# Where in the GpSimd queue the memory tokens of cross attention are loaded

## The chip, the cores and the metric

The kernel runs on one core of one Trainium2 chip. The metric is the device time of one execution in microseconds (us), the median of several executions. The engines of the core are named as the profile names them: PE (matrix products), DVE (vector), ACT (scalar, with activation functions), POOL (GpSimd) and SP, which here only issues loads of weights. DMA queue q1 carries what SP issues, q0 what POOL issues, q10 what ACT issues.

## The reference

One step of a two-layer decoder trunk, for a prompt of 256 tokens and 8 sample tokens that share the weights. Each layer does, with x of width 1024:

```
x += 0.5 * SwiGLU_1(norm(x))
x += TokenMixer(norm(x))        # layer 0: SSD and retention, layer 1: mLSTM
x += CrossAttn(norm(x), memory K/V)
x += 0.5 * SwiGLU_2(norm(x))

mem_kv: k, v = split(rmsnorm(mem_prompt, norm_mem[layer]) @ w_xkv[layer])    # 256 memory tokens
cross_attn: q = norm(x) @ w_xq; softmax(q k / 16) v @ w_xo                   # 4 heads of 256
```

The prompt attends to keys and values made from `mem_prompt`, 256 tokens of 1024 floats (1 MB). Each of the 8 samples attends to its own cached keys and values, 256 x 1024 floats each (1 MB of keys and 1 MB of values per sample and layer).

## The kernel before

All 264 tokens are kept feature by token in SBUF: 128 partitions, 8 tiles of 264 columns. A weight matrix passes through a ring of four slots (`raw`). A chunk of 1 MB is loaded by SP as two DMAs of 512 KB (L205), split by ACT into a high part (`whi`, L212) and by DVE into a low part (`wlo`, L218), and PE then makes three products for each tile (high by high, high by low, low by high, L264 to L266). SP loads chunk c when PE has finished chunk c-4. ACT and DVE split chunk c in the step in which the results of chunk c-2 are taken out of PSUM (`LEAD` is 2). In the class `Linear`, method `both`, a step first splits the later chunk and then evicts, unless the projection is marked `late`. So on ACT and on DVE, each of which works strictly in order, the eviction of chunk c-2 stands behind the split of chunk c.

The output projection of the mixer is such a projection with a residual (`residual`). In layer 0 it has two halves of 8 chunks each, in layer 1 it has 4 chunks. For each chunk, DVE adds the result to x (L408), ACT makes the high part of the next input (`xnh`, L398), DVE the low part (`xnl`, L387), and POOL squares x and adds the squares (L431, L433). The next projection, with `w_xq`, starts with its first chunk taken tile by tile (`kwise`, L244 to L246): for each of the 8 input tiles PE waits until DVE has written that tile's `xnl`.

Behind that first chunk stand, on PE, the statistics of x (`XStat`, two matrix products with ones, L557 and L558) and then `mem_turn`: 16 transposes of the memory tokens `mtok` in four groups of four (L596), each group into a PSUM bank of 512 columns. Two banks take turns. DVE copies groups one and three to `mT` (L616), ACT groups two and four (L614), and a group may only be written when the copy of the group two before it is done. On DVE, the work ahead of the first of these copies is fixed by the order of the stages: the reciprocal of the statistics (L562), then the eviction of the first `w_xq` chunk (`xq`, L450), then the copy.

On POOL's queue, `EarlyKeys` (L2205) stands ahead of the projection (in layer 0 of its second half): it waits until its buffers are free (in layer 0 for the last step of retention's sample rows, in layer 1 until the stores of the mLSTM states have landed), then loads the first four blocks of cached keys, 512 KB each (`load_k`, L2193). Behind it come the projection's squares. Behind these, `Load` in `cross` (L2221) waits until the projection's results are evicted, loads `mtok` with one DMA of 1 MB (L2225) and then key blocks 4 to 7. The semaphore `mem_in` tells PE that `mtok` has landed.

Of the kernel before, what the change touches and what calls it, by code (L numbers as in the profile page):

```python
# [20 lines left out]
P = 128  # L21
# [20 lines left out]
def build(nc, A, O):  # L42
    with ExitStack() as ctx:
# [99 lines left out]
        class Stage:  # L143
# [4 lines left out]
            def pool(S, e): pass  # L148
# [26 lines left out]
        class Linear(Stage):  # L175


            def __init__(S, W, n, kt, tiles, parts, rhs, ready=None, act=None, dve=None, cpu=1, cols=T, turned=False, per=0, kwise=None, pool=None, hooks=None, early=False, ahead=None, straight=False, mid=None, kready=None, late=False):
                S.W, S.n, S.kt, S.tiles, S.parts, S.rhs = W, n, kt, tiles, parts, rhs
                S.ready, S.eact, S.edve, S.cpu, S.cols, S.turned, S.per = ready, act, dve, cpu, cols, turned, per  # L180
                S.c0, S.use0 = tot["chunk"], tot["use"]
                tot["chunk"] += n
                tot["use"] += n // cpu
                S.straight = straight
                S.kready = kready or {}
                S.mid = mid or {}
                S.late = late
                S.ahead = ahead or {}
                S.early = early
                S.kwise, S.epool, S.hooks = kwise, pool, hooks or {}  # L190
                S.next = None
                if linears:
                    linears[-1].next = S
                linears.append(S)
                stages.append(S)
# [175 lines left out]
        def residual(W, n, kt, tiles, parts, rhs, scale, gcol, ready=None, cpu=1, hooks=None, by_token=False, kwise=None, final=None, kready=None):  # L371
# [43 lines left out]
            def pool(S, e):  # L415
# [3 lines left out]
                def add(i, r):  # L419
# [13 lines left out]
                    e.tensor_tensor(acc[:, at, :], acc[:, at, :], sq[:, at, :], ALU.add).then_inc(acc_done, 1)  # L433
                walk(e, S.n, add, first=max([0] + [l + 1 for l in S.hooks]) if cpu == 2 else 0)
            return Linear(W, n, kt, tiles, parts, rhs, ready=ready, act=act, dve=dve, cpu=cpu, pool=pool, hooks=hooks, straight=True, kwise=kwise, kready=kready)

        def copy_out(dst, scale=1.0, n=T):
# [173 lines left out]
        def mv(e, par, out, src, scale=None):  # L611

            if par == 0:
                return nc.scalar.activation(out, src, ACT.Copy, **({} if scale is None else dict(scale=scale)))  # L614
            if scale is None:
                return e.tensor_copy(out, src)  # L616
            return e.tensor_scalar(out, src, scale, None, ALU.mult)
# [309 lines left out]
        def mixer_ab():  # L927
# [1228 lines left out]
            def add_y(e, l, par, use):  # L2156
# [12 lines left out]
        X = {n: sem_of("x_" + n) for n in ("mem_in", "score", "nmax", "exp", "prob", "pv", "oh", "ol", "qb", "kused", "smax", "sexp", "sprob",  # L2169
                                           "spv", "soh", "sol", "pm", "ost", "spo")}  # L2170
# [3 lines left out]
        xbuf = None  # L2174
# [17 lines left out]
        def load_k(e, layer, u):  # L2192
            e.dma_start(xbuf["kc"][u // 4 % 2][:, u % 4, :], A["cache_mem_k"][layer, u // 2, (u % 2) * P:(u % 2 + 1) * P].rearrange("p h d -> p (h d)")).then_inc(kc_in[u % KR], 16)  # L2193

        class EarlyKeys(Stage):
# [8 lines left out]

            def pool(S, e):  # L2205
                S.free(e)
                for u in range(4):
                    load_k(e, S.layer, u)

        def cross(layer):  # L2210

            B = type("B", (), xbuf)
# [7 lines left out]
            class Load(Stage):  # L2220
                def pool(S, e):  # L2221
                    region_free(e)
                    for q, n in kept:
                        e.wait_ge(q, n)
                    e.dma_start(B.mtok[:, :, :], A["mem_prompt"].rearrange("o (b p) d -> p (o b) d", p=P)).then_inc(X["mem_in"], 16)  # L2225
                    for u in range(4, KR):
                        load_k(e, layer, u)

# [83 lines left out]
            def v_out(e, l, par, use):  # L2312
                e.tensor_copy(B.Vt[:, :, bass.ds(l * 256, 256)], psum[:, 2 * par:2 * par + 2, 0:256]).then_inc(bank_free, 1)
            k_turn = behind(lambda: Turn([([(B.Kf[:, k0 + q, b * P:(b + 1) * P], P, P, q * P) for q in range(4)],
                lambda e, bank, par, b=b, k0=k0: mv(e, par, B.Kt[:, b, k0 * P:(k0 + 4) * P], bank)) for b in range(2) for k0 in (0, 4)], ready=k_out))
# [955 lines left out]
        @block.gpsimd  # L3271
        def _(pool):
            for s in stages:
                s.pool(pool)
# [51 lines left out]
```

## Time and profile before

| what | us |
|---|---|
| median of three runs | 1845.1 |
| the three runs | 1844.95, 1845.1, 1847.37 |
| the profiled execution, its time | 1847.39 |
| the profiled execution, its span | 1845.4 |
| PE busy in the span | 1724.8 |
| DVE busy in the span | 1255.1 |
| ACT busy in the span | 848.8 |

The span reaches from the first to the last instruction of the profiled execution; 2.0 us of that execution's time lie outside it. All times of rows are us from the span's start. Cross attention begins at about 749 in layer 0 and at about 1485 in layer 1. A row of the timeline gives the start, the duration, the engine, the line and what it writes and reads; in brackets stands how long the engine had been idle before it, and what it had been waiting for. Where rows are merged, "x16" counts the instructions. The mean granted TensorE clock over the span is 0.971 of full speed.

### The profile page before, as it was taken

Reading aid. Unit: us, or ns where it says so; the run is one execution under the profiler, and the core shown is the slowest. Engines: PE = TensorE matmul, PEld = TensorE weight load, DVE = VectorE, ACT = ScalarE, POOL = GpSimd, SP = SyncE. Lnnn points to the kernel's source line nnn. Section 1 sums busy time; section 2 is a strip of 40 time slices with the busy share of each in tenths; the row PEclk is TensorE's granted clock in tenths of the full one; section 3 lists DMA queues with packets and bytes.
Section 4 is the critical chain, followed back from the end, with each engine's and each line's share of the span. In section 5 each row is a group of like instructions: output and inputs, shape, how many; then the busy total and the mean of one; then the engine's idle time right before and its main releaser. Section 6 shows DMA issues by size and latency. Waiting matters only on the chain.

```text
span 1845.4 us, 34017 instructions
## 1 busy us (share of the span) xinstructions
PE 1724.8 (93%) x13610; PEld 1634.5 (89%) x13610; DVE 1255.1 (68%) x2260; ACT 848.8 (46%) x1156; POOL 251.6 (14%) x353
## 2 busy tenths in 40 slices
PE   7999989898998899989999999999997898999998
PEld 7999989887886689877999999999886887799997
DVE  5765677787576654594677777777656778577764
ACT  5433445364336533433455555444534542344443
POOL 1001100200111112120300121002311122020011
PEclk9999989999999899999999999999999998999999
DMA  8665745445586585586698788889734568578884
GB/s 228 181 173 161 213 129 156 130 126 153 158 250 205 174 272 182 205 310 215 180 255 252 227 254 250 268 249 277 232 103 153 180 233 321 181 206 247 268 274 149
DMA packets 470522, 386.58 MB, mean 209 GB/s; under 512 B 15401, under 2 KB 436549, under 8 KB 470341
## 3 DMA queue, kind: packets, MB, share of 16 engines
q1 hardware_dynamic: 409904, 254.87, 47.4%
q0 software_dynamic: 27200, 97.11, 15.3%
q10 hardware_dynamic: 33280, 32.65, 5.2%
q8 instruction: 99, 1.62, 0.4%
q14 instruction: 39, 0.32, 0.1%
HBM read 346.12 MB, written 38.66 MB: 209 GB/s over the span
## 4 chain that ended last, share of the span: by engine, by line
PE 62%; DVE 15%; ACT 14%; issue 6%; DMA 3%; POOL 0%; ACTq 0%; SPq 0%; DVEq 0%; POOLq 0%
PE psum L264 16%; PE psum L265 16%; PE psum L266 16%; ACT whi L212 5%; DVE wlo L218 5%; ACT late L1819 2%; DVE late L1828 2%; DVE kc L2300 1%; PE psum L596 1%; PE psum L485 1%; PE psum L831 1%; PE psum L2376 1%; DMA raw<-in_w_xkv 1%; PE psum L2471 1%; PE psum L1627 1%
## 5 line engine op out<-in xcount | busy, mean ns | idle before, releaser
L218 DVE TENSOR_TENSOR wlo<-raw,whi 128x2048 fp32r<-128x2048 f32 (+2 forms) x261 | 553.1, 2120 | 267.4 <-ACT whi L212 266.8
L264 PE MATMUL psum<-xnh,whi 128*128 128x264 f32 x2328 | 676.0, 290 | 12.3 <-DVE ht L851 6.9
L265 PE MATMUL psum<-xnl,whi 128*128 128x264 f32 x2328 | 667.4, 287 | 0.0
L266 PE MATMUL psum<-xnh,wlo 128*128 128x264 f32 x2328 | 666.2, 286 | 0.0
L212 ACT ACTIVATE whi<-raw 128x2048 fp32r<-128x2048 f32 (+2 forms) x261 | 461.0, 1768 | 120.0 <-DMA raw<-in_w_xkv 51.4
L264 PEld LDWEIGHTS psum<-xnh,whi 128*128 128x128 f32 x2328 | 446.7, 192 | 24.1 <-issue 22.6
L265 PEld LDWEIGHTS psum<-xnl,whi 128*128 128x128 f32 x2328 | 446.8, 192 | 1.1
L266 PEld LDWEIGHTS psum<-xnh,wlo 128*128 128x128 f32 x2328 | 444.3, 191 | 0.0
L264 PE MATMUL psum<-Hh,whi 128*128 128x264 f32 x704 | 201.6, 286 | 1.6 <-DVE late L1828 1.6
L266 PE MATMUL psum<-Hh,wlo 128*128 128x264 f32 x704 | 200.6, 285 | 0.0
L265 PE MATMUL psum<-Hl,whi 128*128 128x264 f32 x704 | 200.3, 285 | 0.0
L844 ACT ACTIVATE sg<-sg 128x264 f32<-128x264 f32 x88 | 37.4, 425 | 246.9 <-DVE sg L848 246.8
L264 PEld LDWEIGHTS psum<-Hh,whi 128*128 128x128 f32 x704 | 133.0, 189 | 2.0 <-DVE late L1828 1.8
L265 PEld LDWEIGHTS psum<-Hl,whi 128*128 128x128 f32 x704 | 133.2, 189 | 0.4
L266 PEld LDWEIGHTS psum<-Hh,wlo 128*128 128x128 f32 x704 | 133.5, 190 | 0.0
L398 ACT ACTIVATE xnh<-x,g 128x264 fp32r<-128x264 f32 x56 | 27.6, 514 | 148.2 <-DVE x L406 74.9
L431 POOL TENSOR_TENSOR sq<-x 128x264 f32<-128x264 f32 (+2 forms) x52 | 42.4, 815 | 292.7 <-DVE x L406 193.6
L851 DVE TENSOR_TENSOR ht<-sg,psum 128x264 f32<-128x264 f32 x88 | 37.8, 430 | 52.7 <-ACT sg L844 52.7
L1770 POOL DMA_DIRECT2D late<-in_state_ret x32 | 23.3, 729 | 251.7 <-PE psum L831 251.7
L1884 DVE SCALAR_TENSOR_TENSOR late<-psum,keep_k,late 128x512 f32<-128x512 f32 x64 | 45.0, 745 | 8.4 <-ACT late L1875 8.2
L848 DVE TENSOR_TENSOR sg<-psum,rstd 128x264 f32<-128x264 f32 x88 | 37.7, 428 | 15.9 <-PE psum L266 15.6
L433 POOL TENSOR_TENSOR acc<-acc,sq 128x264 f32<-128x264 f32 (+1 forms) x52 | 47.1, 907 | 4.1
(589 smaller groups left out, 2906.6 us busy)
## 6 DMA issues: line engine op xcount, KB each, us to landing
raw<-in_w_ffn_in SPq DMA_DIRECT2D x176, 512.0 KB, 5.2
raw<-in_w_in_ab SPq DMA_DIRECT2D x88, 512.0 KB, 4.6
raw<-in_w_ffn_out SPq DMA_DIRECT2D x64, 384.0 KB, 4.6
out<-late ACTq DMA_DIRECT2D x48, 512.0 KB, 5.2
raw<-in_w_ffn_out SPq DMA_DIRECT2D x64, 320.0 KB, 3.4
sb<-in_state_ret POOLq DMA_DIRECT2D x32, 512.0 KB, 5.7
raw<-in_w_out_ab SPq DMA_DIRECT2D x32, 512.0 KB, 5.1
kc<-in_cache_mem_k POOLq DMA_DIRECT2D x32, 512.0 KB, 6.5
```

The source lines that it names most:

```text
L212: nc.scalar.activation(whi[:, c % SLOTS, 0:m], raw[:, c % SLOTS, 0:m], ACT.Copy).then_inc(hi_done, 1)
L218: nc.vector.tensor_tensor(wlo[:, c % SLOTS, 0:m], raw[:, c % SLOTS, 0:m], whi[:, c % SLOTS, 0:m].bitcast(F32), ALU.subtract).then_inc(lo_d ...
L264: e.matmul(out, a, hi[:, kk, 0:S.cols], start=first, stop=False)
L265: e.matmul(out, a, lo[:, kk, 0:S.cols], start=False, stop=False)
L266: m = e.matmul(out, b, hi[:, kk, 0:S.cols], start=False, stop=final)
L431: e.tensor_tensor(sq[:, at, :], xs, xs, ALU.mult).then_inc(xs_ready, 1)
L433: e.tensor_tensor(acc[:, at, :], acc[:, at, :], sq[:, at, :], ALU.add).then_inc(acc_done, 1)
L844: nc.scalar.activation(sg[:, par, :], sg[:, par, :], ACT.Silu).then_inc(gate_ready, 1)
L848: e.tensor_tensor(sg[:, par, :], psum[:, 2 * par, 0:T], rstd1[:, 0, :], ALU.mult).then_inc(gate_scaled, 1)
L851: e.tensor_tensor(ht[:, par, :], sg[:, par, :], psum[:, 2 * par + 1, 0:T], ALU.mult).then_inc(bank_free, 1)
L1819: ins = nc.scalar.activation(v, v, ACT.Copy, scale=keep_d[:, 8 * (n % 2) + j, n // 2:n // 2 + 1])
L1884: ins = e.scalar_tensor_tensor(out=v, in0=psum[:, S.banks[n % 2], :], scalar=keep_k[:, 2 * h + d, b:b + 1], in1=v, op0=ALU.mult, op1=ALU.add)
```

## The change

The load of `mtok` is taken out of `Load` in `cross` and put into `EarlyKeys`, in front of the first four key blocks and behind the wait that these already had. It is the same DMA, on the same queue, with the same semaphore, in both layers. Nothing else changes.

```diff
             def pool(S, e):
                 S.free(e)
+                e.dma_start(xbuf["mtok"][:, :, :], A["mem_prompt"].rearrange("o (b p) d -> p (o b) d", p=P)).then_inc(X["mem_in"], 16)
                 for u in range(4):
                     load_k(e, S.layer, u)
...
                     region_free(e)
                     for q, n in kept:
                         e.wait_ge(q, n)
-                    e.dma_start(B.mtok[:, :, :], A["mem_prompt"].rearrange("o (b p) d -> p (o b) d", p=P)).then_inc(X["mem_in"], 16)
                     for u in range(4, KR):
                         load_k(e, layer, u)
```

## Rows read from the trace of the kernel before

**Rows 1.** Page, part 4: the chain that ended last, shares by engine.

```profile
PE 62%; DVE 15%; ACT 14%; issue 6%; DMA 3%; POOL 0%; ACTq 0%; SPq 0%; DVEq 0%; POOLq 0%
```

**Rows 2.** Timeline of PE at the transposes of mtok, layers 0 and 1.

```profile
758.00 3.41 PE L596 MATMUL psum<-ident,mtok 128*128 128x128 f32 x16 [2.49 <-DMA mtok<-in_mem_prompt]
...
1496.80 1.09 PE L596 MATMUL psum<-ident,mtok 128*128 128x128 f32 x8 [2.59 <-DMA mtok<-in_mem_prompt]
1498.24 1.09 PE L596 MATMUL psum<-ident,mtok 128*128 128x128 f32 x8 [0.35 <-DVE mT L616]
```

**Rows 3.** Timeline of DVE ahead of the first copy of mtok, layer 0.

```profile
756.05 1.80 DVE L562 RECIPROCAL rstd<-rstd 128x264 f32<-128x264 f32 x1 [2.03 <-ACT rstd L567]
757.89 0.71 DVE L450 SCALAR_TENSOR_TENSOR xq<-psum,rstd 128x528 f32<-128x528 f32 x1
758.69 0.69 DVE L616 COPY mT<-psum 128x512 f32<-128x512 f32 x1
```

**Rows 4.** Timeline of DVE at the same place, layer 1.

```profile
1496.60 0.71 DVE L450 SCALAR_TENSOR_TENSOR xq<-psum,rstd 128x528 f32<-128x528 f32 x1
1497.49 0.69 DVE L616 COPY mT<-psum 128x512 f32<-128x512 f32 x1 [0.19 <-PE psum L596]
```

**Rows 5.** Timeline of POOL around the output projection of layer 1.

```profile
1467.05 2.16 POOL L2193 DMA_DIRECT2D kc<-in_cache_mem_k  x4 [36.73 <-DMA out<-ccb]
...
1470.90 1.06 POOL L431 TENSOR_TENSOR sq<-x 128x528 f32<-128x528 f32 x1 [1.14 <-DVE x L408]
...
1491.19 0.77 POOL L2225 DMA_DIRECT2D mtok<-in_mem_prompt  x1
```

**Rows 6.** Chain that ended last, in order of time, layer 1: start us, us, what.

```profile
1468.57 9.23 DMA raw<-in_w_xq
1477.82 1.93 ACT whi L212
1479.78 2.29 DVE wlo L218
1482.07 0.63 DVE x L408
...
1483.70 1.81 ACT whi L212
1485.54 2.29 DVE wlo L218
1487.84 0.63 DVE x L408
```

**Rows 7.** Timeline of PE, first w_xq chunk of layer 1, fifth input tile.

```profile
1488.91 0.39 PE L244 MATMUL psum<-xnh,whi 128*128 128x264 f32 x1 [0.48 <-DVE xnl L387]
```

**Rows 8.** DMA issues from 1466, 1479 and 1493: count, KB each, median us to landing.

```profile
raw<-in_w_xq SPq DMA_DIRECT2D x2, 512.0 KB, 8.7
...
raw<-in_w_xq SPq DMA_DIRECT2D x2, 512.0 KB, 4.2
...
raw<-in_w_xkv SPq DMA_DIRECT2D x2, 512.0 KB, 11.7
```

**Rows 9.** Page, part 3: queue, packets, MB, share of 16 engines.

```profile
q1 hardware_dynamic: 409904, 254.87, 47.4%
q0 software_dynamic: 27200, 97.11, 15.3%
```

**Rows 10.** Timeline of DVE in the output projection of layer 0, third eviction.

```profile
719.84 0.43 DVE L408 SCALAR_TENSOR_TENSOR x<-psum,x 128x264 f32<-128x264 f32 x1 [0.62 <-PE psum L266]
```

**Rows 11.** Timeline of ACT: the first w_xkv chunk of layer 1.

```profile
1506.16 1.92 ACT L212 ACTIVATE whi<-raw 128x2048 fp32r<-128x2048 f32 x1 [4.39 <-DMA raw<-in_w_xkv]
```

**Rows 12.** Windows of 3 us behind stalls of PE (PEclk: granted clock).

```profile
758.00:761.00 3.00, 2.88 (x16) 2.48 (x17) 1.70 (x3) 0.60 (x1) 0.00 (x0) 0.62 1.03 406
...
1496.80:1499.80 3.00, 2.65 (x22) 2.42 (x23) 1.89 (x3) 1.03 (x2) 0.00 (x0) 1.00 1.03 411
...
1562.65:1565.65 3.00, 3.00 (x7) 2.46 (x8) 0.76 (x3) 0.70 (x3) 0.00 (x0) 0.50 1.04 395
```

## The prediction

> **What bounds the kernel now.** I read the page first: the chain that ended last is PE for 62% of the span, with DVE and ACT taking most of the rest [rows 1]. So PE's stalls count, but where PE is fed by DVE and ACT, their order counts as much. Then I went to the place of the change, the timeline of PE at the transposes of `mtok`. PE stands idle there 2.49 us in layer 0 and 2.59 us in layer 1, and the trace names the load of `mtok` as what ended the wait [rows 2]. That is 5.1 us, the most that this change could win by taking the wait away. Third, I read DVE's timeline at the same moment, since two PSUM banks take turns and the third group of transposes may only start when DVE has copied the first [rows 3, 4]. Fourth, I read POOL's timeline and the landing times of the loads where the transfer goes to [rows 5, 8], and the chain in order of time there [rows 6]. The reader is to see two things: the wait that is removed has a second wait right behind it, and the place that `mtok` moves to is one where a load already ends a wait of the chain.
>
> **Removed: the wait for mtok, layer 0.** With `mtok` there, PE makes the first two groups (8 transposes, 1.09 us at full clock [rows 2]) right behind the statistics and then stops, as both banks are full. The third group needs DVE's copy of the first. DVE's order is reciprocal, eviction of `xq`, copy: 756.05 + 1.80, then 757.89 + 0.71 = 758.60, and the copy starts at 758.69 without any idle time before it [rows 3]. DVE is busy up to 758.60 whatever PE does, because the reciprocal hangs on the statistics and not on `mtok`. So the copy could start at most 0.1 us sooner, and the third group with it. Of the 2.49 us, 2.4 stay, now under the name of DVE. I take 0.
>
> **The same, layer 1.** The eviction ends at 1496.60 + 0.71 = 1497.31, the copy starts at 1497.49 after 0.19 us of waiting for PE [rows 4]. Taking the wait for `mtok` away moves the copy, and with it the third group, 0.2 us forward. Gain 0.2.
>
> **Added on POOL's queue.** The instruction that issues `mtok` takes 0.77 us [rows 5]. In its new place it delays the four key loads, the clearing of the accumulator and the first square behind them. The square stood idle for 1.14 us waiting for DVE [rows 5], so 0.77 is hidden in layer 1; without that cover it would be paid at most once, 0.77. The key blocks are read only in the sample scores, behind all of `w_xq`. There is no new wait: `mtok` stands behind one that the keys had. On the old place the squares are done before, and key blocks 4 to 7 go out 0.77 us sooner, which no stage waits for: 0. Nothing changes on SP's queue by itself.
>
> **Added to the DMA engines, layer 0.** 1 MB more is in flight at the start of the projection's second half. Its weight chunks are asked for four chunks ahead, and are split two chunks before PE needs them. DVE still waits 0.62 us for PE at the third eviction [rows 10], and behind that there are five more chunks, each of which could catch up. A chunk that lands 2 or 3 us late is split late, but before PE asks for it. I take 0; the nearest row that could speak for a loss is the one of layer 1 below, with 2.5.
>
> **Added to the DMA engines, layer 1.** Here is the price. POOL issues four key blocks at 1467.05 [rows 5], and about a microsecond later SP issues the first `w_xq` chunk. It takes 8.7 us to land there; the same load issued at 1479, with no keys beside it, takes 4.2 [rows 8]. So 2048 KB in front of it cost 4.5 us, 2.25 for each 1024 KB. `mtok` is 1024 KB more in front: 2.25 to 2.5 (2.5 if the later half counts, 9.23 against 4.2 [rows 6, 8]). A lower bound is 0, if the chunk gets its share of the engines in any case. For the upper bound the trace has the very pattern of the changed kernel, `mtok`, four key blocks, then a weight chunk, at 1491, where `w_xkv` takes 11.7 us to land [rows 8]. Counted from POOL's first issue to the split that waits for the chunk, that is 1506.16 - 1491.19 = 15.0 us [rows 5, 11] against 1477.82 - 1467.05 = 10.8 [rows 5, 6], so 4.2. I take 2.5, the row of the same transfer in the same place.
>
> Does that delay reach the end? The chain in order of time runs through exactly this load: it lands at 1477.8, ACT's split starts at 1477.82, DVE's at 1479.78, the eviction at 1482.07 (it stands behind the split on DVE), then ACT's `xnh`, the next split at 1483.70 and 1485.54, the last eviction at 1487.84 [rows 6], each starting as the one before it ends. PE at that time is starved by this chain: it waits 0.48 us for the fifth tile of `xnl` [rows 7]. The chunk's landing has no slack, and no other work covers it. So the whole 2.5 us go into the end, and PE waits some 3 us at the fifth tile.
>
> **The clock.** Six stalls of over 2 us stand in the two cross attentions. In the 3 us behind them the granted clock was 0.62, 1.00, 0.50, 1.00, 0.55 and 0.50 (the first, the fourth and the last are shown) [rows 12], so in four of six it was at or near the lower level (1.2 instead of 2.4 GHz). A fall costs, by the same transposes in both layers, 3.41 - 2 x 1.09 = 1.2 us [rows 2]. The stall at the fifth tile is new. Behind it PE is paced by DVE in part, so I put half of that on the path, 0.6 (bounds 0 and 1.2). The stalls at the transposes exist before and after. In layer 0 the clock is low already and can only win (0 to 1.2), in layer 1 it is full and can only lose (0 to 1.2). I take both as they are.
>
> **What moving mtok frees.** At 1491 the first `w_xkv` chunk has 1 MB less in front of it and lands some 2 us sooner. ACT had waited 4.39 us for it [rows 11], but PE reads it only behind the rest of `w_xq`, and the chain there is PE's own products. 0.
>
> **The sum.** 0 (layer 0) - 0.2 + 2.5 + 0.6 = +2.9 us. Against the profiled execution that is a span of 1845.4 + 2.9 = 1848.3. That execution took 1847.39, 2.3 more than the median of the runs, and the runs themselves spread by 2.4, so I add the difference to the median: 1845.1 + 2.9 = 1848.0.
>
> **The rivals.**
> A, the forecast: the `w_xq` chunk lands 2.5 us later, 1848.0. For it speaks that the same load is already slowed by the same queue; against it only that the price is scaled up from one pair of rows.
> B, the same with more of it: the landing goes by the pattern at 1491 (4.2), or the clock falls also at the transposes of layer 1 (1.2). That is -0.2 + 4.2 + 0.6 = +4.6 or -0.2 + 2.5 + 0.6 + 1.2 = +4.1, about 1849.4; with both +5.8, 1850.9. It decides when the fall or the later landing adds over 0.8 to A.
> C, even turns: the two queues share the engines by bytes, so that a chunk of 1 MB is slowed by at most 1 MB of others, and the 2 MB of keys have done that in full. Then `mtok` adds nothing and only -0.2 is left: 1844.9, or 1843.7 if the clock of layer 0 holds as well (-1.2). Against it: 1 MB of others would then have cost 2.25, but the chunk lost 4.5 [rows 8].
> D, the whole wait goes: 1845.1 - 5.1 = 1840.0. It needs DVE to be free earlier, and rows 3 show it busy.
>
> The Trainium skill bears on C. DMA: Bandwidth & Descriptors (Queues, rings and completion order) says that an engine goes round the queues that have work and takes a whole packet from each. This case's packets are 97.11 MB / 27200 = 3.6 KB on POOL's queue and 254.87 MB / 409904 = 0.6 KB on SP's [rows 9]. By that rule POOL's bytes go about six to one ahead, the whole of `mtok` would pass in front of the chunk, and the result is A's; were packets alike in size, it would be C's 1844.9. The measured 8.7 against 4.2 agrees with the uneven share.
>
> **How the numbers follow.** A 0.40, B 0.35, C 0.20, D 0.05. A difference of 0.2% is 3.7 us, about what a measurement of this kernel can tell from no change. A and C lie within it, so same is 0.60; B lies above, slower 0.35; D below, faster 0.05. The range reaches from C with its clock (1843.7, taken as 1843.9) to B with both of its costs (1850.9); it leaves out D and the tails of B and C.
>
> **What would show it.** In the profile after: transposes of `mtok` that start right behind the statistics in both layers, 8 of them, and then PE waiting 2.5 to 3 us for DVE's `mT` copy (right), or 16 in a row (D). In layer 1 the first `w_xq` chunk landing 11 or more us after issue, ACT's split waiting over 2 us for it, and the last eviction of the projection at about 1490 instead of 1487.8 (right), or a landing of 8.7 to 9 again (C). The prediction is wrong in its main step if that landing does not move, and wrong in size if the clock behind the new stall decides more than 0.6.

## The result, and the profile after

The changed kernel is slower by 4.5 us: 1849.55 us against 1845.03, ratio 1.0022 with a 95% interval of 1.0013 to 1.0031. A difference of 0.2% is 3.7 us, so the interval (2.4 to 5.7 us) has that bound inside it. The span of its profiled execution is 1846.7 us, 1.3 more than that of the kernel before. These two spans alone mislead: up to the place of the change the later profile was already 2.0 us ahead (at the sample rows of retention in layer 0, 687.2 against 689.2), for reasons older than the change. So stages are compared below, each from its own start.

| stretch (PE's and SP's rows) | before | after | difference |
|---|---|---|---|
| layer 0, from the sample rows of retention (L2046) to the first sample scores (L831) | 104.16 | 104.03 | -0.1 |
| layer 1, from SP's issue of the first `w_xq` chunk to the statistics (L557) | 25.00 | 29.08 | +4.1 |
| from there to the first sample scores (L831) | 33.26 | 34.56 | +1.3 |
| from there to the statistics behind cross attention (L557) | 114.17 | 111.64 | -2.5 |

First, the transposes. In the timeline of PE of the changed kernel, first layer 0, then layer 1, the eight transposes of the first two groups now run right behind the statistics, with no wait for a DMA:

```profile
753.36 1.04 PE L596 MATMUL psum<-ident,mtok 128*128 128x128 f32 x8
757.27 1.97 PE L596 MATMUL psum<-ident,mtok 128*128 128x128 f32 x8 [2.88 <-DVE mT L616]
...
1496.33 1.04 PE L596 MATMUL psum<-ident,mtok 128*128 128x128 f32 x8
1500.24 1.46 PE L596 MATMUL psum<-ident,mtok 128*128 128x128 f32 x8 [2.88 <-DVE mT L616]
```

Then PE stands idle for 2.88 us again in each layer. It was 2.49 and 2.59 [rows 2], and it has a new name: DVE's copy of the first group. The timeline of DVE in layer 0 shows what that copy stands behind:

```profile
754.07 1.80 DVE L562 RECIPROCAL rstd<-rstd 128x264 f32<-128x264 f32 x1 [2.04 <-ACT rstd L567]
755.91 0.71 DVE L450 SCALAR_TENSOR_TENSOR xq<-psum,rstd 128x528 f32<-128x528 f32 x1
756.53 0.68 DVE L616 COPY mT<-psum 128x512 f32<-128x512 f32 x1
```

The reciprocal, the eviction and the copy follow each other as before [rows 3], without a gap.

Second, the chain in order of time in layer 1 (start us, us, what). The load that heads it has grown from 9.23 to 13.21 us [rows 6], and all that hangs on it moved along, one piece behind the other:

```profile
1466.76 13.21 DMA raw<-in_w_xq
1479.99 1.93 ACT whi L212
1481.94 2.29 DVE wlo L218
1484.23 0.63 DVE x L408
...
1485.87 1.82 ACT whi L212
1487.71 2.29 DVE wlo L218
1490.00 0.62 DVE x L408
```

The timelines of ACT and PE there: ACT waits 4.21 us for the chunk where it had waited 0.22, and PE waits 3.00 us for the fifth tile of `xnl` where it had waited 0.48 [rows 7]. ACT's row before stands first, then the rows after:

```profile
1477.82 1.92 ACT L212 ACTIVATE whi<-raw 128x2048 fp32r<-128x2048 f32 x1 [0.22 <-DMA raw<-in_w_xq]
...
1479.99 1.92 ACT L212 ACTIVATE whi<-raw 128x2048 fp32r<-128x2048 f32 x1 [4.21 <-DMA raw<-in_w_xq]
...
1491.08 0.59 PE L244 MATMUL psum<-xnh,whi 128*128 128x264 f32 x1 [3.00 <-DVE xnl L387]
```

The list of DMA issues of that stretch (count, KB each, median us to landing) has 12.0 us for that chunk, against 8.7 [rows 8]. It is a median over the two halves of 512 KB. The chain above follows the later half, which ACT has to wait for:

```profile
raw<-in_w_xq SPq DMA_DIRECT2D x2, 512.0 KB, 12.0
```

Third, the clock. The windows behind the two stalls of layer 1 (the share behind the five engines' columns is PEclk) show it low behind each of them. Behind the transposes it had been 1.00 in layer 1 [rows 12]:

```profile
1491.00:1495.40 4.40, 4.32 (x24) 4.33 (x25) 4.40 (x5) 3.72 (x4) 4.32 (x6) 0.66 0.17 41
1500.20:1503.00 2.80, 2.76 (x15) 2.77 (x16) 0.69 (x1) 1.26 (x2) 0.00 (x0) 0.61 1.07 375
```

### The profile page after: what moved, and what is told of

Its sections match the earlier page's. It is cut to its first block, busy times and chain, and to the rows that moved or that the text cites. A ratio compares the mean times of both kernels' runs of the same rounds, so it can differ in the third digit from the quotient of the medians.

```text
span 1846.7 us, 34017 instructions
## 1 busy us (share of the span) xinstructions
PE 1722.9 (93%) x13610; PEld 1633.8 (88%) x13610; DVE 1254.8 (68%) x2260; ACT 848.4 (46%) x1156; POOL 251.1 (14%) x353
## 4 chain that ended last, share of the span: by engine, by line
PE 61%; DVE 17%; ACT 13%; issue 5%; DMA 2%; ACTq 0%; POOL 0%; SPq 0%; DVEq 0%; POOLq 0%
PE psum L264 16%; PE psum L265 16%; PE psum L266 16%; DVE wlo L218 6%; ACT whi L212 5%; DVE kc L2300 2%; ACT late L1819 2%; DVE late L1828 2%; PE psum L485 1%; PE psum L596 1%; PE psum L2376 1%; PE psum L2471 1%; PE psum L831 1%; PE psum L1627 1%; DMA raw<-in_w_xq 1%
```

## The experiments

The theory: the loss is made in layer 1 alone, by the first `w_xq` chunk that lands later because `mtok` is in front of it; the wait that was removed at the transposes comes back as a wait for DVE. The first rival: the loss comes from the changed stall at the transposes, in both layers. The second: it comes from POOL's order or its time to issue `mtok`. Where an experiment's ratio is given, it is to the kernel before, run beside it on the same chip; intervals are 95%. The ratio is not the quotient of the two medians: for the kernel with layer 1 alone, below, the medians give 1.0026 and the ratio is 1.0040. Where the two differ, the ratio with its interval counts.

### One layer at a time

```diff
+                if S.layer == 0:            # the other kernel: == 1
                     e.dma_start(xbuf["mtok"]...
...
+                    if layer != 0:          # the other kernel: != 1
+                        e.dma_start(xbuf["mtok"]...
                     for u in range(4, KR):
```

> mtok is loaded early in layer 0 alone; layer 1 is as before. Theory (the first w_xq chunk of layer 1 is pushed back by 4 us): nothing of that happens here, so 0 to -0.3 us against the kernel before, and layer 1's chunk is split within 0.5 us of ACT being free. Rival (the loss is the changed stall at the transposes, with its fall of the clock, in both layers): half of the measured loss, about +2 us.

> mtok is loaded early in layer 1 alone; layer 0 is as before. Theory: all of the loss, +3 to +5 us against the kernel before, ACT waiting about 4 us for the first w_xq chunk and PE 3 us for the fifth tile. Rival (the transposes in both layers): about +2 us.

Early in layer 0 alone: 1845.75 against 1844.2 us, ratio 1.0002 (0.9989 to 1.0016), no difference. Early in layer 1 alone: 1848.98 against 1844.2, ratio 1.0040 (1.0026 to 1.0055), all of the loss. ACT's split of the first `w_xq` chunk in the one and in the other:

```profile
1475.27 1.92 ACT L212 ACTIVATE whi<-raw 128x2048 fp32r<-128x2048 f32 x1 [0.44 <-DMA raw<-in_w_xq]
```

```profile
1476.08 1.92 ACT L212 ACTIVATE whi<-raw 128x2048 fp32r<-128x2048 f32 x1 [4.41 <-DMA raw<-in_w_xq]
```

The stall at the transposes changed in the same way in both layers (2.87 us in layer 0 of the first, 2.87 in layer 1 of the second), but the time moved in one only. The interval of the first reaches to 1.0016, 3.0 us, so by itself it does not exclude the 2 us of the first rival. That of the second does, and in the profile of the first the stretch of layer 0 from L2046 to the first sample scores took 104.02 us, against 104.16 before. So the loss does not come from the stall in both layers. That it does not come from the stall in layer 1 is left to the run that loads `mtok` behind the chunk.

### Behind the keys in place of in front of them

```diff
                 S.free(e)
-                e.dma_start(xbuf["mtok"]...
                 for u in range(4):
                     load_k(e, S.layer, u)
+                e.dma_start(xbuf["mtok"]...
```

> mtok is loaded early in both layers, but behind the first four key blocks in place of in front of them. Theory (the megabyte itself is in front of the chunk): the order on POOL's queue makes no difference, the chunk lands some 13 us after its issue and the loss is +3 to +5 us. Rival (the keys are held back by mtok, or POOL's issue of it is in the way): the loss goes, 0 us.

1850.88 us, ratio 1.0045 (1.0029 to 1.0061). The split of the chunk waits as long:

```profile
1480.77 1.92 ACT L212 ACTIVATE whi<-raw 128x2048 fp32r<-128x2048 f32 x1 [4.00 <-DMA raw<-in_w_xq]
```

The order of `mtok` and keys on POOL's queue makes no difference that shows. POOL's time to issue `mtok`, 0.71 us in the changed kernel, stands ahead of the squares in either order, so this run does not test it. The changed kernel's own timeline of POOL does: the first square still stood idle for 0.45 us waiting for DVE, where it had stood 1.14 [rows 5]:

```profile
1469.08 1.06 POOL L431 TENSOR_TENSOR sq<-x 128x528 f32<-128x528 f32 x1 [0.45 <-DVE x L408]
```

So the issue is covered, and the second rival falls as well.

### The same megabyte, behind the chunk

Layer 0 as in the changed kernel. In layer 1 POOL issues `mtok` behind its second square of the projection. (Two added lines shift L596 to L598, and the lines near it likewise, in this kernel and in the one below that is built on it.)

```diff
                     e.tensor_tensor(acc[:, at, :], acc[:, at, :], sq[:, at, :], ALU.add)...
+                    if behind_square and l == behind_square[0]:      # (1, load_mtok), layer 1 only
+                        behind_square[1](e)
```

> Layer 0 as in the changed kernel; in layer 1 POOL issues mtok behind the second square of the output projection, when the first w_xq chunk has landed. The transposes find it there, as in the changed kernel. Theory: the chunk lands as before (9 us), no loss, 0 to -0.5 us against the kernel before; PE still waits 2.9 us for DVE's copy between the second and the third group. Rival (the stall at the transposes): the loss stays, +2 to +4 us.

1845.02 against 1844.2 us, ratio 1.0011 (1.0001 to 1.0020). ACT waits 0.45 us for the chunk, as before the change, and PE waits for DVE at the transposes as in the changed kernel:

```profile
1474.92 1.92 ACT L212 ACTIVATE whi<-raw 128x2048 fp32r<-128x2048 f32 x1 [0.45 <-DMA raw<-in_w_xq]
...
1495.04 1.09 PE L598 MATMUL psum<-ident,mtok 128*128 128x128 f32 x8 [2.87 <-DVE mT L618]
```

Most of the loss is gone with the chunk's delay, while the stall stays: the interval ends at 1.0020, and those of the two kernels above that lose, on the same chip, begin at 1.0026 and 1.0029. The time did not come out at or below the kernel before, as was expected, but 0.2 to 3.7 us above it; what makes that rest is open. In its profile the stretch of layer 1 from SP's issue to the statistics behind cross attention is no longer than before (172.24 us against 172.43).

### How the landing goes with the bytes in front

Two kernels change the amount in front of the chunk. The first loads no keys early in layer 1 (all eight blocks go out behind the projection), so that `mtok` alone is in front. The second loads half of `mtok` early in layer 1 and the other half in the old place; PE waits for both.

```diff
-                for u in range(4):
+                for u in range(4 if S.layer == 0 else 0):
...
-                    for u in range(4, KR):
+                    for u in range(4 if layer == 0 else 0, KR):
```

```diff
+                    e.dma_start(xbuf["mtok"][:, 0, :], A["mem_prompt"][0, 0 * P:1 * P, :])...   # early
...
+                        e.dma_start(B.mtok[:, 1, :], A["mem_prompt"][0, 1 * P:2 * P, :])...     # old place
```

> mtok early in both layers; in layer 1 the first four key blocks are not issued early but with the later four, behind the projection. So 1 MB stands in front of the w_xq chunk, not 2 (before) or 3 (changed kernel). Theory (landing by the bytes in front): it lands 6 to 7 us after issue, ACT does not wait for it, no loss: 0 to -0.5 us, unless the 4 MB of keys at 1491 push the first w_xkv chunk past its use, which would be a new wait of ACT of 2 us or more there. Rival (mtok itself, by its issue or its place, is what delays the chunk): the chunk still lands 11 us or more after issue and the loss stays.

> As the changed kernel, but in layer 1 only the first half of mtok (128 tokens, 512 KB) is loaded early, the other half in its old place. Theory (landing by the bytes in front, 1 to 2 us for each 512 KB): the chunk lands some 11 us after its issue, ACT waits about 2 us for it, loss +1 to +2.5 us. Rival (a share of the engines that is used up by the keys already): lands as before, no loss.

Keys late: 1845.32 against 1844.49 us, ratio 1.0001 (0.9991 to 1.0011). The chunk lands in 6.4 us and ACT splits it without waiting:

```profile
raw<-in_w_xq SPq DMA_DIRECT2D x2, 512.0 KB, 6.4
...
1474.92 1.90 ACT L212 ACTIVATE whi<-raw 128x2048 fp32r<-128x2048 f32 x1
```

Half early: 1846.17 us, ratio 1.0013 (1.0004 to 1.0022). The chunk lands in 10.1 us and ACT waits 3.07:

```profile
raw<-in_w_xq SPq DMA_DIRECT2D x2, 512.0 KB, 10.1
...
1477.52 1.91 ACT L212 ACTIVATE whi<-raw 128x2048 fp32r<-128x2048 f32 x1 [3.07 <-DMA raw<-in_w_xq]
```

| in front of the chunk on POOL's queue | KB | median us to landing | first half, later half, us | ACT's wait for it, us |
|---|---|---|---|---|
| nothing (a later chunk of the kernel before) | 0 | 4.2 | 3.64, 4.69 | |
| `mtok` | 1024 | 6.4 | 5.93, 6.89 | 0 |
| four key blocks (before) | 2048 | 8.7 | 8.25, 9.23 | 0.22 |
| four key blocks and half of `mtok` | 2560 | 10.1 | 8.03, 12.08 | 3.07 |
| four key blocks and `mtok` (changed) | 3072 | 12.0 | 10.78, 13.21 | 4.21 |

The even turns of case C are out: the later half lands later with every row of the table, whether the bytes in front are those of `mtok` or of the keys. `mtok` in its new place is harmless when the keys are not there too.

But the bytes in front are not all that counts. With half of `mtok` in front the first half of the chunk landed no later than before, and the later half 2.85 us later. The DMA view from SP's first issue to the landing of the later half shows what SP's queue had moved by then (packets, MB), first before, then with half of `mtok`, then in the changed kernel:

```profile
q1 hardware_dynamic: 1280, 1.28, 39.7%
...
q1 hardware_dynamic: 1972, 1.97, 46.9%
...
q1 hardware_dynamic: 1793, 1.79, 39.2%
```

The chunk itself is 1.05 MB; the rest belongs to chunks issued behind it, the next of them 5.8 us after the first in all three. In the six traces with up to 2 MB in front the sum is 1.11 to 1.41 MB, in the five with more 1.77 to 1.97. So when more stands in front, the later half also lands behind more of what SP issued after it.

### The wait behind the wait

The transposes of `mtok` are put ahead of the statistics on PE, ACT and DVE, so that DVE copies before it takes the reciprocal. This was run with the loads of the kernel that issues `mtok` behind the chunk (the chunk is not delayed), with those of the changed kernel, and with those of the kernel before.

```diff
-            ... ahead={0: behind(XStat)}, hooks={0: mem_turn, 1: mem_stat, 2: mem_apply})
+            ... ahead={0: mem_turn + behind(XStat)}, hooks={1: mem_stat, 2: mem_apply})
```

> Loads as in e4 (mtok is there and the w_xq chunk is not pushed back), and the transposes of mtok stand ahead of the statistics of x on PE, ACT and DVE, in place of behind them. Theory of the second wait (what was left of the stall is DVE's reciprocal and eviction ahead of the copy): DVE is free for the copies, PE waits under 1 us between the groups and not 2.9, in both layers, and the clock stays up; 2 x 2 us and up to 2 x 1 us for the clock: -4 to -6 us against the kernel before, 1840. Rival (the statistics then come 2 us later and the eviction of xq with them, which the next chunk waits for): 0 to -1 us.

> The changed kernel (mtok in front of the keys in both layers) with the transposes of mtok ahead of the statistics. Theory (the two effects add): the gain of e5 against e4, some -7 us, on the changed kernel's +4.5, so -1.5 to -4 us against the kernel before; the first w_xq chunk of layer 1 still lands 12 us after its issue and ACT waits 4 us for it. Rival (once the second wait is gone the chunk's delay is covered): as e5, -6 us or more.

> The kernel before with the transposes of mtok ahead of the statistics, mtok loaded in its old place. Theory (both are needed: mtok there, and the copies ahead of the reciprocal): PE now waits some 3.5 us for mtok behind the first w_xq chunk in each layer, and the statistics stand behind that; -1 to +2 us against the kernel before. Rival (the reordering alone makes the gain of e5, the early load nothing): -5 us or more.

With `mtok` issued behind the chunk: 1838.0 against 1844.49 us, ratio 0.9963 (0.9949 to 0.9977). It beats the kernel before by 6.5 us. On the changed kernel: 1843.49 against 1846.61, ratio 0.9989 (0.9979 to 0.9998). On the kernel before: 1846.73 against 1846.61, ratio 1.0004 (0.9992 to 1.0016).

The timeline of the first, PE in layer 0, DVE in layer 0, PE in layer 1:

```profile
751.53 1.03 PE L598 MATMUL psum<-ident,mtok 128*128 128x128 f32 x8
752.91 1.09 PE L598 MATMUL psum<-ident,mtok 128*128 128x128 f32 x8 [0.35 <-DVE mT L618]
...
752.16 0.69 DVE L618 COPY mT<-psum 128x512 f32<-128x512 f32 x1 [1.07 <-PE psum L598]
753.60 0.69 DVE L618 COPY mT<-psum 128x512 f32<-128x512 f32 x1 [0.75 <-PE psum L598]
755.45 1.80 DVE L564 RECIPROCAL rstd<-rstd 128x264 f32<-128x264 f32 x1 [1.15 <-ACT rstd L569]
...
1486.60 1.03 PE L598 MATMUL psum<-ident,mtok 128*128 128x128 f32 x8
1488.24 1.10 PE L598 MATMUL psum<-ident,mtok 128*128 128x128 f32 x8 [0.61 <-DVE mT L618]
```

PE waits 0.35 and 0.61 us between the groups in place of 2.88, the copy waits for PE and no longer for DVE's own work, and the transposes run at 1.03 to 1.10 us for eight, at full clock, in both layers. From L2046 to the first sample scores, layer 0 takes 100.17 us, 4.0 less than before. From SP's issue of the first `w_xq` chunk to the first sample scores, layer 1 takes 55.49 us against 58.27 before, 2.8 less. The second shows that the two effects stand side by side: the groups of layer 0 run as above, while the chunk in layer 1 still comes late (ACT's timeline):

```profile
753.28 1.09 PE L596 MATMUL psum<-ident,mtok 128*128 128x128 f32 x8 [0.35 <-DVE mT L616]
...
1475.92 1.92 ACT L212 ACTIVATE whi<-raw 128x2048 fp32r<-128x2048 f32 x1 [4.32 <-DMA raw<-in_w_xq]
```

The third shows that the order alone gains nothing, since PE then waits for the load:

```profile
756.29 1.26 PE L596 MATMUL psum<-ident,mtok 128*128 128x128 f32 x8 [3.32 <-DMA mtok<-in_mem_prompt]
...
1495.59 3.87 PE L596 MATMUL psum<-ident,mtok 128*128 128x128 f32 x16 [3.38 <-DMA mtok<-in_mem_prompt]
```

So the early load was one of two conditions for taking the stall away, and the change fulfilled only that one.

## Why the prediction came out as it did

The measured 1849.55 lies in the range, 1.5 above the forecast of 1848.0, and on case B (1849.4). The mechanism held, one term was too small, and one effect behind the scores was not foreseen.

**The removed waits.** Forecast: 0 in layer 0, 0.2 gained in layer 1, since DVE's reciprocal and eviction hold the copy. Layer 0 measured -0.1 us, the stall is there as 2.88 us for DVE, and with the order of the stages turned it goes. In layer 1 the third group started 4.81 us behind the statistics, against 5.08, so 0.3 was gained. Right, and shown.

**Added on POOL's queue and to the engines in layer 0.** Forecast: 0. The kernel with layer 0 alone is the same as before within its interval, its stretch of layer 0 took 104.02 us against 104.16, and in the changed kernel POOL's first square in layer 1 still waited 0.45 us for DVE. Right.

**The landing in layer 1.** Forecast 2.5, measured 13.21 - 9.23 = 4.0. This is the term that was mis-sized. It was scaled from the row of the same place, and that row set the later half (9.23) against a median over both halves (4.2); later half against later half (4.69) it gives 2.3 for each 1024 KB. The third 1024 KB did cost the first half of the chunk 2.5 us (8.25 to 10.78), but the later half, which ACT waits for, 4.0. The amount in front had been taken for all that counts. What it left out goes with the loads behind: when the later half was whole, 0.5 MB more of them had passed than before the change. Once POOL's bytes were through, SP's queue moved 1.04 MB in 3 us (1477.2 to 1480.2), so these 0.5 MB stand for some 1.5 us, an estimate from these two rows, which is about what the forecast lacked. Whether the next chunk took turns from the later half, or some DMA engines fell behind while the others went on to the next chunk, the trace does not tell, and no run took it apart. The row of the same pattern at 1491, kept as the upper bound with 4.2, came closer, in part by luck: SP issued nothing more behind the `w_xkv` chunk there until 1505.

**Its way to the end.** Forecast: no slack, the whole delay passes through ACT's split, DVE's split, the eviction and the next split to PE's fifth tile. It did: from SP's issue to the statistics the stretch grew by 4.1 us, 4.0 of them the landing. The stall at the fifth tile was forecast as some 3 us and is 3.00.

**The clock.** Forecast 0.6 behind the new stall and nothing behind the transposes of layer 1. Behind the new stall the clock was 0.66, but that cost only about 0.1 us (4.35 us from the fifth tile to the statistics, against 4.25): the slower products took the place of waits for DVE's tiles, which had been 0.21 and 0.47 us behind the fifth tile and were none in the changed kernel. Behind the transposes the clock was 0.61, as case B had it, and the stretch to the scores grew by 1.3. That this is a price of the change is not shown. In the kernel with layer 0 alone, whose layer 1 is that of the kernel before, the same stretch took 34.22 us, 1.0 more than in the kernel before, and its sixteen transposes took 3.70 us, where twice eight at full clock take 2.2:

```profile
1494.01 3.70 PE L596 MATMUL psum<-ident,mtok 128*128 128x128 f32 x16 [2.36 <-DMA mtok<-in_mem_prompt]
```

So "in layer 1 it is full" was true of the one execution that had been read. In the kernel with layer 1 alone it was the other way round than in the changed kernel: 5.48 us from the fifth tile to the statistics, and no fall at the transposes (1.09 us for eight). Both places together took 1.4 us more than before in the changed kernel and 1.2 in that one; the place changes from run to run.

**What the prediction did not see.** By the first sample scores the changed kernel had lost 5.4 us in layer 1, by the end of cross attention 2.9. In the three kernels that load the whole `mtok` early in layer 1 beside the keys, with the stages in their old order, the loss was 5.3 to 5.4 us at the scores, and then 1.5 to 4.1 of it came back. The forecast had put 0 on this stretch. That the 2.9 at its end equals the forecast's +2.9 is luck: the forecast had neither the full 5.4 nor the return. It does not hang on `mtok` being gone from its old place: with the transposes first and the loads of the kernel before, 3.1 us were lost by the scores and 2.4 came back. The stretch is one where ACT waits for the `w_xkv` chunks, in all 31.1 us before and 25.7 after (waits of ACT from 1500 to 1600: us, times, longest). But in the kernel with layer 0 alone, whose layer 1 is that of the kernel before, it was 23.2. In this order:

```profile
ACT whi L212 <- DMA raw<-in_w_xkv: 31.1, 4, 15.8
```

```profile
ACT whi L212 <- DMA raw<-in_w_xkv: 25.7, 4, 14.2
```

```profile
ACT whi L212 <- DMA raw<-in_w_xkv: 23.2, 4, 13.9
```

A difference of this size in the waits comes without the change, so these rows do not show where the time came back, and no experiment took it apart. It stays open.

**Case C and the rule weighed there.** The Trainium skill (DMA: Bandwidth & Descriptors, Queues, rings and completion order) has each DMA engine go round its queues packet by packet. The trace agrees. While both queues were at work in the changed kernel (1470.4 to 1476.2) they moved nearly the same number of packets, 494 of POOL's (48 of them under 512 B) and 493 of SP's:

```profile
q0 software_dynamic: 494, 1.83, 79.0%
q1 hardware_dynamic: 493, 0.50, 24.7%
```

POOL's packets there were 3.7 KB on average and SP's 1.0, so POOL's bytes went some 3.7 to one ahead. The six to one of the prediction came from averages over the whole execution [rows 9]. Either way most of POOL's bytes pass first.

**Case D**, the whole wait gone, needed DVE free, and the turned order shows what it would have been worth: the gain that this change by itself could not reach.

## What to carry to other kernels

Before a wait is removed, read what the waiting engine would wait for next, on every engine that takes turns with it: here a second wait of about the same length stood right behind, and only moving the load and turning DVE's order together paid, 6.5 us where the load was also kept behind the chunk. A load that is moved earlier is put in front of other loads, and its price is the delay of the first one that a chain hangs on; look for a load that already ends a wait where the transfer is to go, and place the new one behind it. And before a gain or loss of 1 us is read from a stretch, read the same stretch in a second execution of unchanged code.

## What the runs showed of the hardware

The landing of a 1 MB weight chunk on SP's queue grew with what POOL had issued ahead of it: for its later half 4.7 us with nothing, 6.9 with 1 MB, 9.2 with 2, 12.1 with 2.5, 13.2 with 3. While both queues were at work they moved packets nearly one for one (494 and 493), so the queue with the longer packets, 3.7 KB against 1.0, went ahead. Not expected was how much of the loads issued 5.8 us and more after the chunk passes before its later half is whole: SP's queue had moved 1.28 MB by then before the change and 1.79 after it, of which the chunk is 1.05. Nor was it expected that stalls of nearly the same length left the clock differently: behind 2.88 us at the transposes of layer 1 the eight transposes took 1.46 us in the changed kernel (granted clock 0.61 in the 2.8 us from their start), and behind 2.87 us 1.09 in the kernel with layer 1 alone (1.00). In both, PE had run eight transposes in 1.04 us just before the stall.
